# Gate and up weights in separate slots of 512 columns, the bf16 copy in 2 KB parts, and part of it written in the second tile

### Which function is being tuned?

```python
def swiglu(x, w_gate, w_up, w_down):
    return (jax.nn.silu(x @ w_gate) * (x @ w_up)) @ w_down

def reference(x, ln_g, ln_b, ffn_w_gate, ffn_w_up, ffn_w_down, ...):
    for i in range(DEPTH):
        f = swiglu(x, ffn_w_gate[i, 0], ffn_w_up[i, 0], ffn_w_down[i, 0])
        x = layer_norm(ALPHA * x + 0.5 * f, ln_g[i, 0], ln_b[i, 0])
        j = i // N_MIXERS
        if i % N_MIXERS == 0:
            h = chunked_spatial_gating(x, a_w_in[j], ...)
        else:
            h = retention(x, b_w_in[j], b_w_out[j])
        x = layer_norm(ALPHA * x + h, ln_g[i, 1], ln_b[i, 1])
        f = swiglu(x, ffn_w_gate[i, 1], ffn_w_up[i, 1], ffn_w_down[i, 1])
        x = layer_norm(ALPHA * x + 0.5 * f, ln_g[i, 2], ln_b[i, 2])
    return x
```

### What does the change do?

It does three things. After the first pair of the first feed-forward, blocks 0 to 19 of the hidden columns are taken four at a time, with the gate weights of 512 columns in one slot and the up weights in another; both are needed before a block is finished. The last two blocks stay as they were, so there are 11 slots in each feed-forward as before. The copy in DRAM is laid out as four parts of 2 KB per partition, each part being contiguous over the partitions, and is written and read in such parts. The slots of gate and up from block 8 on are copied in the second tile, which loads them in float32 again, and the third and fourth tile read the copy.

```diff
@@ Ring.pump
             if hit is not None:
                 all_ = P.sub(self.slots[s], 0, lo, BF16)
-                P.op(P.pool, lambda e, o=all_.ap, i=hit.ap: e.dma_start(out=o, in_=i), reads=[hit], writes=[all_],
+                o3 = all_.ap.rearrange("p (q c) -> p q c", c=SLOT_BYTES // 8)
+                P.op(P.pool, lambda e, o=o3, i=hit.ap: e.dma_start(out=o, in_=i), reads=[hit], writes=[all_],
                      dma_sem=self.sems[s][0])
@@ Ring.keep
-    def keep(self, key):
-        if key[0] != 0 or self.single:
+    def keep(self, key, tile=0):
+        if key[0] != tile or key[0] + 1 >= self.ntiles:
             return
...
-        row = Tl(self.kern.wc[i, :, 0:n], "dr_wc", i, i + 1)
+        w = SLOT_BYTES // 8
+        row = Tl(self.kern.wc[i, 0:n // w].rearrange("q p c -> p q c"), "dr_wc", i, i + 1)
         self.cached[key[1:]] = row
         src = P.sub(self.slots[s], 0, n, BF16)
+        src = Tl(src.ap.rearrange("p (q c) -> p q c", c=w), "sb", src.c0, src.c1)
@@ Kern.__init__
-        self.wc = dt("w_cache", [96, 128, SLOT_BYTES // 2], BF16).ap()
+        self.wc = dt("w_cache", [97, 4, 128, SLOT_BYTES // 8], BF16).ap()
@@ Kern
+    def ffn_parts(self, li, j):
+        parts = [("p", 4 * i, 4) for i in range(5)] + [("gu", 20, 2)]
+        if (li, j) == (0, 0):
+            parts[0:1] = [("gu", 0, 2), ("gu", 2, 2)]
+        return parts
@@ Kern.plan_loads
-            for i in range(11):
-                sl = slice(i * 256, (i + 1) * 256)
-                R.add(t + ("gu", i), [(wg[:, :, sl], KD, 256), (wu[:, :, sl], KD, 256)], False)
+            for (kind, f0, n) in self.ffn_parts(li, j):
+                sl = slice(f0 * 128, (f0 + n) * 128)
+                if kind == "gu":
+                    R.add(t + ("gu", f0), [(wg[:, :, sl], KD, 256), (wu[:, :, sl], KD, 256)], False)
+                else:
+                    R.add(t + ("g", f0), [(wg[:, :, sl], KD, 512)], False)
+                    R.add(t + ("u", f0), [(wu[:, :, sl], KD, 512)], False)
@@ Kern.ffn
-        units = [(i, g) for g in range(NG) for i in range(4)] + [(i, g) for i in range(4, 11) for g in range(NG)]
+        parts = self.ffn_parts(li, j)
+        head = [p for p in parts if p[1] < 8]
+        units = [(p, g) for g in range(NG) for p in head] + [(p, g) for p in parts if p[1] >= 8 for g in range(NG)]
         first = ti == 0 and si == 0
-        for (i, g) in units:
-            key = base + ("gu", i)
-            wg, wu = R.get(key)
-            for fl in range(2):
-                fc = i * 2 + fl
+        for ((kind, f0, nfl), g) in units:
+            if kind == "gu":
+                keys = [base + ("gu", f0)]
+                wg, wu = R.get(keys[0])
+            else:
+                keys = [base + ("g", f0), base + ("u", f0)]
+                (wg,), (wu,) = R.get(keys[0]), R.get(keys[1])
+            for fl in range(nfl):
+                fc = f0 + fl
...
-                if g == 0 and fl == 1:
-                    R.keep(key)
+                if g == 0 and fl == nfl - 1:
+                    for key in keys:
+                        R.keep(key, 0 if f0 < 8 else 1)
                 u += 1
             if g == NG - 1:
-                R.release(key)
+                for key in keys:
+                    R.release(key)
```

More of the change, by code:

```diff
@@ L208, in __init__ @@
         self.sizes = {}
-        self.single = kern.ntiles == 1
+        self.ntiles = kern.ntiles
         self.free = deque(range(NSLOT))
```

### What does the profiler show before the change?

The page is one execution under the profiler, slowest core; times in us unless marked ns, Lnnn a source line. Parts: engine busy times, 40 slices in busy tenths (PEclk is TensorE's granted clock), DMA queues, the critical chain, the costliest instruction groups (busy, mean ns, idle before and its releaser), DMA issues.

```text
span 5576.1 us, 75051 instructions; the slowest of 8 cores (5528.5 to 5576.1 us)
## 1 busy us (share of the span) xinstructions
PE 5403.9 (97%) x25039; PEld 2467.1 (44%) x25548; DVE 2407.5 (43%) x5008; ACT 1519.3 (27%) x2660; POOL 291.1 (5%) x466
## 2 busy tenths in 40 slices
PE   7999989899999999999999999999999999999999
PEld 3444444344444444444444444444444444444444
DVE  2563324661326432465233633256432362326643
ACT  2242112441114212253111422125311232213521
POOL 1001010010000000000000000000000000000000
PEclk9999999999999999999999999999999999999999
DMA  9798897889712413334341241343444224324341
GB/s 190 174 182 142 140 191 145 156 162 200 218 60 101 106 57 121 108 91 146 95 166 48 102 112 54 120 117 99 140 110 144 68 74 123 86 84 127 103 131 48
DMA packets 522041, 674.98 MB, mean 121 GB/s; under 512 B 314688, under 2 KB 430400, under 8 KB 474560
## 3 DMA queue, kind: packets, MB, share of 16 engines
q0 software_dynamic: 177280, 400.59, 29.6%
q1 hardware_dynamic: 344384, 269.57, 19.4%
HBM read 567.30 MB, written 134.22 MB: 126 GB/s over the span
## 4 chain that ended last, share of the span: by engine, by line
PE 86%; DMA 6%; DVE 4%; issue 3%; ACT 1%; POOL 0%; DVEq 0%; SPq 0%; ACTq 0%; POOLq 0%
PE ps L304 86%; DMA arena<-arena 2%; DMA arena<-ffn_w_up 2%; DVE arena L341 2%; DVE arena L323 1%; ACT arena L318 1%; DMA arena<-ffn_w_down 1%; DMA rot_tab<-arena 0%; DVE arena L329 0%; DVE arena L331 0%; DMA arena<-a_w_in 0%; POOL arena L240 0%; DVEq L186 0%; SPq L348 0%; SPq L350 0%
## 5 line engine op out<-in xcount | busy, mean ns | idle before, releaser
L304 PE MATMUL ps<-arena 128*128 128x512 bf16 (+1 forms) x24963 | 5394.9, 376 | 147.4 <-DMA arena<-ffn_w_up 36.8
L304 PEld LDWEIGHTS ps<-arena 128*128 128x128 bf16 x25472 | 2460.6, 98 | 3081.3 <-issue 208.3
L318 ACT ACTIVATE arena<-ps 128x512 f32<-128x512 f32 (+1 forms) x1344 | 791.2, 595 | 2378.7 <-PE ps L304 2187.5
L323 DVE TENSOR_TENSOR arena<-arena,ps 128x512 bf16<-128x512 f32 x704 | 482.3, 688 | 1814.8 <-PE ps L304 1748.1
L318 ACT ACTIVATE arena<-arena 128x1024 bf16<-128x1024 f32 (+4 forms) x570 | 591.2, 1046 | 1592.9 <-DVE arena L341 800.4
L341 DVE SCALAR_TENSOR_TENSOR arena<-arena 128x1 f32<-128x1 f32 (+3 forms) x1512 | 776.6, 518 | 162.4 <-DVE arena L341 10.6
L341 DVE SCALAR_TENSOR_TENSOR arena<-arena,ps 128x1024 f32<-128x1024 f32 (+1 forms) x320 | 389.8, 1218 | 494.7 <-PE ps L304 494.5
L245 POOL DMA_DIRECT2D arena<-w_cache x288 | 153.9, 536 | 3864.7 <-PE ps L304 3827.7
L323 DVE TENSOR_TENSOR arena<-arena 128x512 bf16<-128x512 f32 (+3 forms) x524 | 233.5, 446 | 68.4 <-DVE arena L341 17.2
L331 DVE TENSOR_SCALAR arena<-arena 128x1 f32<-128x1 f32 (+3 forms) x500 | 126.6, 253 | 292.8 <-ACT arena L318 233.3
L323 DVE TENSOR_TENSOR arena<-ps,arena 128x512 f32<-128x512 f32 (+1 forms) x290 | 188.8, 686 | 110.8 <-PE ps L304 103.1
(11 more groups left out here) (24 smaller groups left out, 76.3 us busy)
## 6 DMA issues: line engine op xcount, KB each, us to landing
arena<-w_cache POOLq DMA_DIRECT2D x276, 1024.0 KB, 5.8
w_cache<-arena SPq DMA_DIRECT2D x92, 1024.0 KB, 11.4
arena<-ffn_w_gate POOLq DMA_DIRECT2D x44, 512.0 KB, 41.9
arena<-ffn_w_up POOLq DMA_DIRECT2D x44, 512.0 KB, 46.5
arena<-ffn_w_down POOLq DMA_DIRECT2D x20, 1024.0 KB, 43.0
arena<-x SPq DMA_DIRECT2D x32, 512.0 KB, 5.9
out<-arena SPq DMA_DIRECT2D x32, 512.0 KB, 3.2
x_spill<-arena SPq DMA_DIRECT2D x28, 512.0 KB, 3.5
```

Source lines behind the costliest of these rows:

```text
L304: P.op(P.pe, lambda e: e.matmul(o, l, r, start=start, stop=stop, **kw), reads=reads, writes=[out], signal=signal)
L318: P.op(P.act, lambda e: e.activation(o, i, func, **kw), reads=[in_] + list(extra_reads), writes=wr)
L323: P.op(P.dve, lambda e: e.tensor_tensor(o, a, b, op), reads=[in0, in1], writes=[out])
```

### What were the times without the change?

| | before |
|---|---|
| time, median of 3 runs | 5587.21 us (5581.25 to 5589.34) |
| the profiled execution: time, span | 5577.68 us, 5576.1 us (core 4, the slowest) |
| spans of the 8 cores | 5528.5 to 5576.1 us |
| TensorE busy, share of the span | 5403.9 us, 97% |
| VectorE, ScalarE, GpSimd busy | 43%, 27%, 5% |
| packets under 2 KB, of all | 430400 of 522041 |
| copies written to DRAM, read back | 92 and 276 of 1 MB, landing in 11.4 and 5.8 us |
| DMA share, slices 1 to 10 of 40 | 9 7 9 8 8 9 7 8 8 9 tenths |
| DMA share, slices 12 to 40 | 1 to 4 tenths |

### What did the forecast say?

The prediction took TensorE, busy for 97% of the span, to bound the kernel, with transfer waits only in the first tile. It summed 13 + 5 + 5 - 6 to about 17 to 20 us off 5587: 5568 us, range 5535 to 5598.

### Did it help?

The edit saved 0.56% of the run time.

In some executions the cores of one group of four, or of both, get a lower clock whatever the kernel, and such executions are left out of every ratio here. The changed kernel then took 5552.05, 5553.15 and 5559.46 us, and the kernel before, in the same series, 5581.25, 5587.21 and 5589.34 us (with all five executions of each counted, the medians are 5559.46 and 5589.34 us). The ratio is 0.9944, 95% interval 0.9922 to 0.9967, so the change made the kernel 0.56% or about 31 us faster. The profiled execution spans 5550.5 us on its slowest core, against 5576.1 us.

What follows compares the result with a forecast made beforehand.

Steps and rivals of the forecast that it cites:

- first premise: Whole kernel: TensorE waits for transfers only in the first tile, 36.8 us for up weights and 9.6 us for down weights.
- 100 us for the moved copies: First tile, hardware queue: 28 of 92 slot copies go to the second tile, so about 100 us of DMA time leaves.
- 80 us for the longer runs of columns: First tile, software queue: 512-column slots save 2 us for each of 42 slots, so another 80 us of DMA time leaves.
- 13 us at the down products: First tile: waits for down weights vanish, with the lowered clock around them, some 13 us gained.
- 5 us at up weights: First tile: half of two up-weight waits outside the kernel start and the feed-forward border goes, about 5 us gained.
- The two that were to be halved together: First tile: the two up-weight waits outside the kernel start and the feed-forward border, half of them gained, about 5 us.
- giving back at the start of the kernel: Kernel start: the 8.2 us wait for the third slot becomes one for the fourth, about 6 us worse.
- gain at the border of two feed-forwards: Border near 720 us, waits 2.8 and 10.3 us: two faster slots come earlier, with less work between, about 5 us gained.
- other side that it feared: Four feed-forward starts: if bursts limit the first tile, second-slot waits cost 31 us against 13 gained, 5605 us; slower 0.21.
- hide its extra work: Second tile: 28 float32 slots read again and written, some 240 us more DMA in about 1380 us, should hide.
- Parts of 2 KB cost the copies little: The bf16 copies in DRAM: writing and reading them in 2 KB parts costs them little; no size given.

### Why the time was forecast rightly and the reason was not

The main cause of the measured outcome is the bf16 copy in parts of 2 KB. Where the spatial gating hands over to the next feed-forward, six slots come free within 10 us and 6 MB of copies are loaded at once, just when the last three DMA transposes of activations are issued. With copies loaded in packets of 8192 bytes, these three landed in 24.2, 29.2 and 13.7 us on the slowest core in the third tile, the last was issued some 9 us later than after the change since ScalarE waited for the first, and TensorE stood still for 9.8 us and ran at the lower clock for some 10 us, from the middle of that wait on. With packets of 4096 bytes they landed in 6.8, 14.8 and 6.8 us, and it didn't stop. The six copies were done sooner too, in 22.3 us in place of 36.9. In the third and fourth tile that stage went from 163.6 and 164.0 us to 151.9 and 151.9 us in the median core, 24 us together; the slowest core's span fell by 26 us, and the median core ended 21 us earlier. The parts of 2 KB alone gave a ratio of 0.9961 (0.9940 to 0.9982), the whole change 0.9944 (0.9922 to 0.9967), and the whole change without them 0.9999 (0.9973 to 1.0025).

The contention is shown, and not only argued: with the 8 KB rows kept and four of the six loads held back by 12 to 21 us, the three transposes landed in 10.1, 3.4 and 4.0 us (the first beside the two loads that were left), the stage took 151.9 us on every core, and the ratio was 0.9956 (0.9933 to 0.9978). The Trainium skill, in "DMA: Bandwidth & Descriptors", section "Queues, rings and completion order", says that each DMA engine takes turns between the queues that have work for it, and drains a whole packet of one before it switches. By that rule a transpose waits for one packet of the copies at each turn, and shorter packets shorten the wait; the landing times go that way (median of the three 24.2 and 6.8 us). That a turn is exactly one packet, and that what the profile counts as a packet is the packet of that section, is not shown by any run here. Taking turns doesn't explain by itself that the copies landed sooner as well.

Point by point:

- The forecast was 19 us faster (5568 us, range 5535 to 5598); 31 us were measured (5559.46 us). Direction and range held by luck: the sum had all its terms in the first tile, and that tile ended only 1.4 us earlier in the median core (1452.8 us against 1454.2), less than the 2.6 us between profiles of the same code.
- Its first premise failed: that TensorE waits for transfers only in the first tile. From 1400 us on the slowest core of before waited 10.3 us for transposes, 9.8 of them at once, and the median core lost some 12 us at each of two hand-overs:

```profile
PE ps L304 <- DMA arena<-arena: 10.3, 2, 9.8
```

- DMA time leaving the first tile was put at 100 us for the moved copies and 80 us for the longer runs of columns. The hardware queue lost 79 us and the software queue 86, so the sizes held. The working of the second was loose: it counted 42 slots of 512 columns where the first tile has 38, and took its saving from slots that landed in 10.5 us and half slots of 256 columns that landed in 13.6. After the change, which leaves those transfers as they were, the half slots landed in 7.9 us and the whole ones in 10.7, so that difference was not one of the length of runs.
- The step that failed next is that this relief turns into fewer waits, 13 us at the down products and 5 us at up weights. Waits for down weights did vanish, 9.6 us of them on the slowest core, but the median core had only 1.3: the down product of the second feed-forward fell from 89.2 to 76.0 us there, and from 77.5 to 76.0 us in the median core. Waits for up weights stayed at 35.3 us, from 36.8 on the slowest core (28.6 from 25.7 us in the median core). The two that were to be halved together, 3.7 and 5.0 us, became 6.3 and 3.7. All six waits of the changed kernel's slowest core lie at the start of the kernel or ended within 23 us of the start of a feed-forward, whose slots have just come free. That they end when the next slots land, whatever the load of the DMA engines over the tile, is a reading of these places and not tested by itself.
- The giving back at the start of the kernel was seen and undersized: a wait of 13.4 us for the fourth slot, and a 5.8 us wait for gate weights before it, against the 8.2 and 3.4 us before. The matmuls behind it began 9 us later (at 64.2 us against 54.9 us), where 6 were forecast. The gain at the border of two feed-forwards was of the forecast kind, 5.7 and 0.4 us of waiting left from 10.3 and 2.8, 7 us for the 5 forecast. The other side that it feared, 31 us lost at the starts of four feed-forwards, didn't come: their gate and up products took 674.5 us together in the first tile, from 669.9 (sums of medians).
- The second tile was said to hide its extra work. It didn't quite: gate and up of its second and of its last feed-forward take 156.0 and 156.1 us, where they take 152.1 and 151.9 us with all copies made in the first tile. That is 8 us paid, and the first tile ended at 1453.9 us without the move, 1 us later, which is within its spread. By time the two can't be told apart (0.9969, 0.9928 to 1.0009, without the move).
- "Parts of 2 KB cost the copies little" was nearly true (a copy read back landed in 7.7 us, from 5.8, and nobody waited for it), and looked only at the copies. Nothing asked what else was in flight beside them. The later tiles were set aside since their DMA share is 1 to 4 tenths on the average, while the share at the hand-over was 1.05 for 27 us. The wait was in the trace of before: 9.8 us for transposes, up to 3277 us, in a stretch of 28 us with a granted clock of 0.82.

What stays open: whether it is the length of the packets or the layout in DRAM that helps, and why the copies themselves land sooner. With parts of 4 KB the copies were loaded in 4096-byte packets as well, and the stage took 152.1 and 152.5 us. Also open is how much of the change's 31 us is the slowest core's luck: with rows of 8 KB that stage was between 0 and 17 us too long, by core and tile. The parts alone, in another series, gave 0.39% or 22 us.

### What carries over to other kernels?

A mean DMA share of 3 tenths says nothing of a burst: look for the places where many buffers come free at once, and for small transfers that an engine will soon wait for, such as transposes of activations, in the same microseconds. There, either hold back the prefetches that nobody needs soon or split them finer. Holding four of six back took the whole wait away in all three tiles; splitting them took it away in the third and fourth tile, and left 1.4 us in the second. And a queue that has been made lighter pays only where the wait that ends last was for throughput, so size the waits one by one by what starts them.

### What did the runs show of the hardware?

- DMA transposes of 256 KB were held up by copies on another queue: beside six 1 MB copies loaded in 8192-byte packets, three of them took 24.2, 29.2 and 13.7 us to landing; in 4096-byte packets 6.8, 14.8 and 6.8 us; beside two copies in 8192-byte packets one took 10.1 us, and the two behind it, with the copies landed or about to, took 3.4 and 4.0 us.
- The copies suffered as well: all six landed within 36.9 us of the first issue with 8192-byte packets and within 22.3 us with 4096-byte packets (medians of 16 hand-overs: 35.6 and 23.8 us).
- Rearranging a partition's 8 KB into parts of 2 KB or of 4 KB both gave packets of 4096 bytes when the copy was loaded, and over the whole kernel the loads landed in 7.7 us in place of 5.8 with parts of 2 KB. GpSimd took 752 ns to issue one, in place of 536 ns.
- An idle time of 9.8 us on TensorE brought about 10 us at the lower clock, half of it behind the idle time: the stage with 11.9 us of waits was 14.8 us too long.
